# First block's attention: the first maxima ahead of the latent queries, the first latent heads turned one pair later, two weight splits moved

### Which function is being tuned?

```python
for l in range(DEPTH):                                  # DEPTH = 2
    proj = h @ w_in[l]                                  # q_d, k_d, v_d, cq, ckv, k_rope
    q_d, k_d = rms_norm(q_d, g_q_dil[l]), rms_norm(k_d, g_k_dil[l])
    # dilated: s = q k - slope * distance; max, exp, sum, and values
    o_dil = dilated_attention(q_d, k_d, v_d, positions, slopes)
    # latent: queries and keys are normalised, 32 of 96 columns are rotated
    q_nope = rms_norm(q[..., :MLA_NOPE], g_qn)
    q_rot = rope(rms_norm(q[..., MLA_NOPE:], g_qr), pos)
    k_nope = rms_norm(kv[..., :MLA_NOPE], g_kn)
    k_rot = rope(rms_norm(k_rope, g_kr), pos)
    o_mla = ...                                         # softmax(q k * scale) v
    mix = jnp.concatenate([o_dil, o_mla], axis=-1) @ w_out[l]
    x = x + gt1[:, None] * mix
```

### What does the change do?

Five things are moved. On DVE the first pair's maxima come ahead of the latent queries (in layer 1 ahead of the last 48-column refinement of the norms too). On PE, in layer 0, the small modulation products come behind the first scores. The joining of the latent queries and keys comes one pair later (gp 2, not 1), and PE turns the first latent heads at gp 3, in the order: wait, turn them, turn the probabilities of pair 3, scores of pair 4. Splits of output pieces 0, 1, 2 go from behind pairs 0, 1, 4 to pairs 0, 3, 5, and ahead of the copies of the turned probabilities. The rests of pieces 0 and 1 go from pairs 1 and 2 to pairs 3 and 5.

```diff
-MLA_GROUPS = {2: (0, 1), 3: (2, 3), 4: (4, 5), 5: (6, 7)}
-SPLIT_AT = {0: 0, 1: 1, 4: 2}
-REST_AT = {1: 0, 2: 1, 7: 2}
+MLA_GROUPS = {3: (2, 3), 4: (4, 5), 5: (6, 7)}
+SPLIT_AT = {0: 0, 3: 1, 5: 2}
+REST_AT = {3: 0, 5: 1, 7: 2}
...
                 store_rows(l, 3 + gp // 4, gp % 4)
+                if gp in SPLIT_AT:
+                    split_to(w + SPLIT_AT[gp])
+                if gp == 3:
+                    store_mla(0)
+                    store_mla(1)
                 copy_turned(gp, 0)
...
                     exp_head(gp + 1, 1)
-                if gp in SPLIT_AT:
-                    split_to(w + SPLIT_AT[gp])
...
-            refine(48)
+            if l == 0:
+                refine(48)
...
-            mla_queries()
             max_head(0, 0)
             max_head(0, 1)
             if l == 0:
                 store_mod(0, 2)
+            else:
+                refine(48)
+            mla_queries()
...
                 elif gp == 1:
                     mla_rotated()
+                elif gp == 2:
                     mla_joined()
...
-            if l == 0:
-                for q in range(4):
-                    reduce_mod(0, 2, q)
...
             score_pair(0)
+            if l == 0:
+                for q in range(4):
+                    reduce_mod(0, 2, q)
...
-                if gp < H - 1:
+                if gp == 3:
+                    pe.wait_ge(mla_norm, l + 1)
+                    turn_mla(0)
+                    turn_mla(1)
+                    turn_pair(gp)
                     score_pair(gp + 1)
-                turn_pair(gp)
-                if gp == 2:
-                    pe.wait_ge(mla_norm, l + 1)
+                elif gp < H - 1:
+                    score_pair(gp + 1)
+                    turn_pair(gp)
+                else:
+                    turn_pair(gp)
```

### What did one profiled run look like?

The page is one execution under the profiler, slowest core; times in us unless marked ns, Lnnn a source line. Parts: engine busy times, 40 slices in busy tenths (PEclk is TensorE's granted clock), DMA queues, the critical chain, the costliest instruction groups (busy, mean ns, idle before and its releaser), DMA issues.

```text
span 1786.4 us, 27050 instructions
## 1 busy us (share of the span) xinstructions
PE 1704.6 (95%) x10625; PEld 1467.5 (82%) x10625; DVE 1195.1 (67%) x1488; ACT 961.8 (54%) x1265; POOL 67.6 (4%) x61
## 2 busy tenths in 40 slices
PE   5989999999898999999999999999999999999997
PEld 3767899988577999888888999888887787887875
DVE  2684777767748555637575444637578888998886
ACT  2665544446654444536454434546456776767774
POOL 0050000000400000000000000000000000000000
PEclk7899999999899999999999999999999999999999
DMA  9565488845546555554254555454255999999994
GB/s 339 174 224 189 161 297 274 277 155 187 167 139 223 194 188 188 163 164 142 95 179 152 183 189 180 151 168 142 95 185 185 329 320 333 337 324 341 342 327 143
DMA packets 278899, 381.65 MB, mean 214 GB/s; under 512 B 8851, under 2 KB 217946, under 8 KB 278794
## 3 DMA queue, kind: packets, MB, share of 16 engines
q1 hardware_dynamic: 276576, 377.26, 64.0%
q0 software_dynamic: 416, 1.44, 0.3%
q10 hardware_dynamic: 1802, 1.50, 0.3%
HBM read 379.12 MB, written 1.05 MB: 213 GB/s over the span
## 4 chain that ended last, share of the span: by engine, by line
PE 82%; DVE 10%; ACT 4%; issue 2%; DMA 1%; POOL 0%; SPq 0%; DVEq 0%; ACTq 0%
PE bank L1909 69%; DVE w_low L1134 4%; ACT w_high L574 3%; PE bank L1957 2%; PE bank L2004 1%; PE bank L2018 1%; PE bank L2157 1%; DMA raw<-in_w_mod_dram 1%; PE bank L2190 1%; DVE turned L1186 1%; PE bank L2351 1%; DVE mod_sums L1215 1%; ACT probs L902 1%; DVE h_low L1174 1%; PE bank L2212 1%
## 5 line engine op out<-in xcount | busy, mean ns | idle before, releaser
L1134 DVE TENSOR_TENSOR w_low<-raw,w_high 128x2048 fp32r<-128x2048 f32 (+3 forms) x325 | 712.1, 2195 | 296.5 <-ACT w_high L574 294.7
L574 ACT ACTIVATE w_high<-raw 128x2048 fp32r<-128x2048 f32 (+3 forms) x325 | 595.9, 1836 | 223.1 <-PE bank L1909 217.8
L1909 PE MATMUL bank<-h_high,w_high 128*128 128x256 f32 x1248 | 358.7, 287 | 5.0 <-DVE h_low L1174 2.4
L1909 PE MATMUL bank<-h_low,w_high 128*128 128x256 f32 x1248 | 353.6, 283 | 0.0
L1909 PE MATMUL bank<-h_high,w_low 128*128 128x256 f32 x1248 | 353.4, 283 | 0.0
L1909 PE MATMUL bank<-w_high,h_high 128*128 128x512 f32 (+2 forms) x768 | 300.6, 391 | 12.7 <-DVE w_low L1134 11.4
L1909 PE MATMUL bank<-w_high,h_low 128*128 128x512 f32 (+2 forms) x768 | 292.9, 381 | 0.0
L1909 PE MATMUL bank<-w_low,h_high 128*128 128x512 f32 (+2 forms) x768 | 292.5, 381 | 0.0
L1909 PEld LDWEIGHTS bank<-h_high,w_high 128*128 128x128 f32 x1248 | 239.6, 192 | 13.7 <-issue 4.6
L1909 PEld LDWEIGHTS bank<-h_low,w_high 128*128 128x128 f32 x1248 | 239.8, 192 | 1.3
L1909 PEld LDWEIGHTS bank<-h_high,w_low 128*128 128x128 f32 x1248 | 239.7, 192 | 0.0
(11 more groups left out here) (291 smaller groups left out, 1799.0 us busy)
## 6 DMA issues: line engine op xcount, KB each, us to landing
raw<-in_w_gu_exp_dram SPq DMA_DIRECT2D x160, 512.0 KB, 5.5
raw<-in_w_in_dram SPq DMA_DIRECT2D x52, 1024.0 KB, 5.2
raw<-in_w_mod_dram SPq DMA_DIRECT2D x48, 1024.0 KB, 5.5
raw<-in_w_dn_exp_dram SPq DMA_DIRECT2D x40, 1024.0 KB, 6.6
raw<-in_w_mlp_in_dram SPq DMA_DIRECT2D x32, 1024.0 KB, 5.7
raw<-in_w_mlp_out_dram SPq DMA_DIRECT2D x32, 1024.0 KB, 4.9
raw<-in_w_gu_dense_dram SPq DMA_DIRECT2D x22, 1024.0 KB, 5.1
raw<-in_w_out_dram SPq DMA_DIRECT2D x16, 1024.0 KB, 5.0
```

Source lines behind the costliest of these rows:

```text
L574: return nc.scalar.activation(dst, src, ACT.Copy, scale=scale)
L1134: V.tensor_tensor(wlo[w % SPLIT][:, 0:n], raw[raw_of(w) % RAW][:, 0:n], whi[w % SPLIT][:, 0:n].bitcast(F32), ALU.subtract).then_inc(raw_us ...
L1909: ins = T.matmul(out, lhsT, rhs, start=start and i == 0, stop=stop and i == len(pairs) - 1)
```

### How long did it take before?

| | us |
|---|---|
| median of 3 (lowest, highest) | 1785.78 (1784.88, 1786.11) |
| profiled execution, its span | 1788.26, 1786.4 |
| PE, DVE, ACT, POOL busy | 1704.6, 1195.1, 961.8, 67.6 |
| layer 0: first scores end, first maximum begins (DVE) | 109.5, 110.08 |
| layer 0: 16 small products L2018 (PE) ahead of the first scores | 1.68 |
| layer 0: latent queries and keys joined (DVE), first turned (PE) | 130.06, 130.12 |
| layer 0: step of pair 4 begins on PE (L2004) | 142.20 |
| layer 1: first scores end, first maximum begins | 451.0, 454.52 |
| layer 1: joined, step of pair 4 begins on PE | 474.51, 486.79 |

### What did the forecast say?

PE's start on the step of pair 4 bounds each layer, with DVE setting the pace ahead. Savings of 6 us at half speed or 13 at full, weighted to 7, gave 1779.0 us, range 1773.5 to 1783.5.

### What happened to the run time?

The edit hardly moved the run time (-0.24%).

The changed kernel took 1782.00 us (median of 12 executions, lowest 1781.31), the kernel before 1786.07 (median of 12, 1784.32 to 1791.21). The ratio is 0.9976, with a 95% interval of 0.9969 to 0.9984: 4 us faster, and clear of the noise. One of the twelve executions of the changed kernel took 6413.33 us, with a mean granted clock of 0.438 over the whole program, and is left out of the ratio; without it the median is 1781.92 us and the highest 1783.66.

A forecast was written before the change was run, and what follows sets the result against it.

The forecast's parts named there:

- 7.5 us of full-speed work in that stretch: PE between the joining and the step of pair 4: 7.5 us before; 3.0 us done during the wait, 4.5 left.
- its case of a full clock: PE behind the joining: if the clock stays full, each layer saves about 6.4 us, 13 in sum; three in ten per layer.
- 6 and 13 us: Savings over both layers: 6 us with PE at half speed, 13 at full, 7 weighted toward the first.
- The earlier maxima: First maxima on DVE: dilated pairs come forward 2.1 us in layer 0 and 3.4 in layer 1, with POOL's biases.
- first turns at 130.5 and 474.1 us: Joining behind pair 3's maxima, some 3 us of DVE work: expected within 0.5 us of before, at 130.5 and 474.1.
- The clock, step that failed in layer 0: PE ahead of the turns idles some 3 us and falls to half speed: 9.1 us instead of 12.1.
- The splits, the term that was mis-sized: Moved splits and rests fall where ACT and DVE wait: counted as nothing.
- The way to a slower kernel: Idle before the turns grows or clock falls newly, dilated pairs too: 4 us a layer, ending at 1788 us; slower 0.05.

### Why was the prediction right, and where it was off?

**Outcome.** Forecast were 1779.0 us (1773.5 to 1783.5) and a faster kernel; measured were 1782.0 us and a ratio of 0.9976. The direction and the range hold. The forecast gain was 7 us and the measured one 4. That the range holds is in part luck, as errors of opposite sign met in it: the clock fell for less time than the forecast took as likely, while a split that it counted as nothing and losses behind the change took time back.

**Main cause of the gain.** It lies between the first turn of the latent queries and the step of pair 4, from where PE is busy without a gap for over 40 us in either kernel. That stretch of layer 0 took 12.08 us before and 6.51 after (12.22 and 7.92 in layer 1). Two experiments divide it. With the order of before and the clock kept up by idle products in PE's wait, it takes 8.7 us: some 3.4 us were PE at half speed after an idle time of 3.01 us, and these products alone made the kernel 1.7 us faster by the medians (ratio 0.9985). With the new order, and the split of pair 3 (1.90 us on ACT) put behind the two copies of the first latent heads, it takes 4.9 us: 3.8 more come from the modulation quarter and the values and sums of pair 2, done during the wait instead of behind it (3.0 us of work, and 0.9 that PE idled behind the quarter in the old order). In layer 0 the changed kernel adds 1.6 us again by the split. The later joining, the new order and the moved splits and rests, without the earlier maxima, gave a ratio of 0.9982 to before.

The stretches are 5.6 and 4.3 us shorter, 9.9 in all. The first turn came 0.55 us later in layer 0 and, counted from that layer's first scores, 1.1 us later in layer 1, which leaves the 8.2 us at pair 4 of layer 1; some 2 of these were lost behind it, and the traced execution of before was 2.2 us above its median, which leaves the 4.1 us of the medians.

**The sum.** The forecast had 7.5 us of full-speed work in that stretch and 4.5 left by the change; with the clock full they measured 7.6 (in the old order, with 24 idle products in the wait) and 4.9 (in the new order, with the split behind the copies), so these terms were nearly right. But its case of a full clock doesn't follow from them: from 142.20 us to 130.5 and 4.5 more it is 7.2 us in layer 0, and 8.2 in layer 1, where it said 6.4 for each; at half speed the same sum gives 3.6 us in layer 1, where it said 3.3. And 6 and 13 us, weighed by its three chances in ten, make 8 and not 7.

**The earlier maxima.** The forecast was 2.1 us in layer 0 and 3.4 in layer 1, used up by joining the queries and keys one pair later, behind pair 3's maxima: first turns at 130.5 and 474.1 us. In layer 0 that held, with 130.67. In layer 1 the turn came at 470.70, but its first scores began 4.95 us earlier than before, so set against the times of before it is 475.65, 1.5 us late. The preparation of the queries, now behind the first maxima, runs beside POOL's bias making: the refinement's end and the queries took from 448.30 to 454.29 us, where they had taken 450.98 to 454.49. Alone, the earlier maxima made the kernel 4.5 us faster by the medians (ratio 0.9985), with six executions of ten at 1778.5 to 1781.7 us and four at 1784.8 to 1786.4. Added to the rest of the change they bring little: from the end of the weight products to pair 4 of layer 0 it is 30.9 us with them and 32.2 without, and from the first scores to pair 4 of layer 1 33.7 and 33.1.

**The clock, step that failed in layer 0.** Of the first turn the forecast said: "I expect PE still to idle some 3 us ahead of it and to fall to half speed". PE idled 1.62 us in both layers. The clock stayed full in layer 0 (1.00 in the window from 130 to 140 us, 0.53 before); in layer 1 it fell to half speed for a part only (0.66 in 475 to 480 us). The forecast gave a full clock three chances in ten for each layer.

**The splits, the term that was mis-sized.** "The moved splits and rests fall where ACT and DVE wait, and I count nothing for them." The split that moved to pair 3 (a weight piece of the output projection made into its high part) takes 1.90 us on ACT and stands ahead of the two copies of the first latent heads, and PE waited 1.72 us for the second copy in both layers. With that split behind the copies, and nothing else changed, the kernel took 1778.04 us (ratio to before 0.9957), 4 us below the changed one. The stretch from the first turn to pair 4 is 1.6 us shorter by it in layer 0, and 3.1 in layer 1, where PE then stayed at full speed too. The moved rests, by the trace, were not nothing either, but a gain: with splits and rests both in their old places a rest of 2.29 us stood ahead of the joining, the first turn came 3.1 us later, and the kernel took 1784.87 us (0.9993). The forecast had put the joining at 130.5 us as if no rest stood there, and counted that nowhere.

**Given back behind the change.** At pair 4 of layer 1 the trace of after is 8.2 us ahead, at the end 6.3. Half speed in parts of 550 to 560 us (clock 0.83) and of 1340 to 1352 us (0.72) fell on work of PE there, and the lead went from 8.0 to 7.3 and then to 6.0 us. The forecast let every saved microsecond reach the end. That these falls follow from the change isn't shown: the kernel before with nothing but 12 idle products in that wait has them too (0.83 in 550 to 560 us, 0.86 in 1340 to 1352), and of before only one execution was traced.

**The way to a slower kernel** was, in the forecast, half speed in places where it hadn't been. It happened, at 110.36 us in layer 0 (eight scores in 2.08 us, 1.13 before), but cost nothing there: DVE was busy with the queries until 114.22 us, and PE had turned pair 0 by 114.1. With the earlier maxima alone the clock stayed full at this place, and the maxima of pair 1 began 8.07 us behind the start of the first scores in both kernels.

### What carries over to other kernels?

Work placed "where an engine waits" has to be checked against what that engine does next: a conversion of 1.9 us ahead of two copies that the busiest engine waited for took back half of the gain, and one place further on PE waited for it no more. When two engines wait for a third, put the busiest engine's remaining work ahead of the wait and only what needs the data behind it; that shortened both the idle time and what followed it here, and the clock fell for less time. Where the clock may fall or not, look at how the executions group and not at one trace: the same kernel took 1778.5 and 1786.4 us.

### What did the runs show of the hardware?

**Idle time and the clock.** PE's idle time of 3.01 us was followed by half speed in the trace of before (four turns in 1.09 us), and one of 3.02 us at the same place, with the earlier maxima alone, by full speed (0.64 us). So the length of that idle time alone doesn't settle it. A fall also came without idle time: after, in layer 0, eight scores took 2.08 us right behind 16 products of one column and one modulation quarter, with PE busy for 13.99 of the 14 us from 104 to 118 (clock 0.88). With the earlier maxima alone the same products in the same order were followed by full speed (eight scores in 1.13 us at 110.22), so this order doesn't settle it either.

**DVE held up by POOL.** Some operations of DVE with two inputs in SBUF took 0.9 to 1.1 us longer than their like. The timelines of DVE and of POOL after:

```profile
105.51 1.30 DVE L1158 TENSOR_TENSOR statistics<-statistics 128x48 f32<-128x48 f32 x1
...
110.52 1.55 DVE L1367 TENSOR_TENSOR turned<-turned,statistics 128x512 f32<-128x512 f32 x1 [0.15 <-DVE mod_columns L1231]
```

```profile
105.46 1.28 POOL L538 TENSOR_TENSOR turned<-turned,constants 128x512 f32<-128x512 f32 x1
...
110.25 1.27 POOL L538 TENSOR_TENSOR dilated_bias<-dilated_bias,constants 128x512 f32<-128x512 f32 x1
```

The refinement that takes 0.21 us elsewhere took 1.30 and ended at 106.81, just behind POOL's addition (106.74). The scaling that takes 0.69 us by itself began 0.27 us behind another and ended 0.55 us behind its end (112.07 and 111.52). DVE seems to stand still until POOL's operation with two inputs is done. The Trainium skill, "Advanced Engine Details and Errata", section "GPSIMD Details", says that POOL shares a read and a write interface with DVE and conflicts with DVE instructions that have two SBUF inputs; the trace agrees, with these 1.30 and 1.55 us. It fits what the queries lost by moving behind the first maxima (2.56 us before, 3.70 after in layer 0), and that the joining took 1.4 us (129.19 to 130.62) when it ran behind the last bias, and 2.5 us (127.53 to 130.06) in before, where one of its additions took 1.52 us in place of 0.42 beside POOL's last one (128.18 to 129.44).
